# Attention of a decoder step on eight cores: cache units at even distances, and the last block's transposes and copies in other places

**Trace summary.** The page is one execution under the profiler, slowest core; times in us unless marked ns, Lnnn a source line. Parts: engine busy times, 40 slices in busy tenths (PEclk is TensorE's granted clock), DMA queues, the critical chain, the costliest instruction groups (busy, mean ns, idle before and its releaser), DMA issues.

```text
span 3035.2 us, 48897 instructions; the slowest of 8 cores (3010.3 to 3035.2 us)
## 1 busy us (share of the span) xinstructions
PE 2803.3 (92%) x17584; PEld 1612.7 (53%) x17584; DVE 1638.7 (54%) x3147; ACT 982.5 (32%) x2065; POOL 189.1 (6%) x351
## 2 busy tenths in 40 slices
PE   3899998898999999998979999999889999999896
PEld 2655555544555555554456555554455555555543
DVE  2544586454656455564545347764546545556454
ACT  2411232453322022235523103245522312223452
POOL 0000001001000000000100000100100000000000
PEclk9899999998999999999989999999999999999998
DMA  9032344346312332283561213434632221326356
GB/s 223 3 71 54 50 79 77 64 81 114 56 29 36 49 50 49 50 105 66 98 132 36 43 32 74 84 63 85 109 65 46 39 49 39 67 49 79 69 108 159
DMA packets 79178, 214.71 MB, mean 71 GB/s; under 512 B 18944, under 2 KB 24192, under 8 KB 78752
## 3 DMA queue, kind: packets, MB, share of 16 engines
q0 software_dynamic: 48384, 173.04, 34.3%
q1 hardware_dynamic: 30560, 38.55, 4.9%
HBM read 364.95 MB, written 21.73 MB: 127 GB/s over the span
## 4 chain that ended last, share of the span: by engine, by line
PE 80%; DVE 7%; DMA 5%; ACT 4%; issue 3%; SPq 0%; DVEq 0%; POOL 0%; ACTq 0%; POOLq 0%
PE PSA L298 70%; PE PSA L364 2%; DMA WB<-w_in_c 2%; PE PSA L278 2%; PE PSA L488 2%; ACT YA L752 2%; DMA XP<-x 2%; DVE SCR L927 1%; DMA SCR<-cv 1%; DVE H L829 1%; PE PSA L467 1%; PE PSA L479 1%; ACT SQ L616 1%; DVE NM L1079 1%; PE PSA L504 1%
## 5 line engine op out<-in xcount | busy, mean ns | idle before, releaser
L298 PE MATMUL PSA<-H,WB 128*128 128x512 bf16 (+2 forms) x10240 | 1876.5, 343 | 29.8 <-DMA WB<-w_in_c 11.2
L298 PEld LDWEIGHTS PSA<-H,WB 128*128 128x128 bf16 x10240 | 1006.9, 99 | 843.7 <-issue 83.7
L298 PE MATMUL PSA<-YA,WB 128*128 128x512 bf16 (+2 forms) x2560 | 460.2, 338 | 1.9 <-DMA WB<-w_out_c 1.6
L840 DVE TENSOR_TENSOR XP<-PSA,XP 128x512 f32<-128x512 f32 (+2 forms) x480 | 277.2, 585 | 331.9 <-PE PSA L298 331.8
L601 ACT ACTIVATE SCR<-PSA 128x512 f32<-128x512 f32 (+5 forms) x320 | 164.7, 515 | 641.8 <-PE PSA L298 632.8
L298 PEld LDWEIGHTS PSA<-YA,WB 128*128 128x128 bf16 x2560 | 250.1, 98 | 200.7 <-issue 3.3
L601 ACT ACTIVATE YA<-PSA 128x512 bf16<-128x512 f32 (+2 forms) x400 | 202.9, 513 | 438.0 <-PE PSA L298 438.0
L616 ACT ACTIVATE SQ<-XP 128x1024 bf16<-128x1024 f32 (+2 forms) x180 | 158.1, 888 | 365.9 <-DVE XP L840 292.2
L1048 DVE SCALAR_TENSOR_TENSOR SCR<-SCR,GV 128x512 f32<-128x512 f32 (+1 forms) x320 | 205.9, 643 | 92.8 <-ACT SCR L601 75.5
L829 DVE SCALAR_TENSOR_TENSOR H<-XP,GV,RS 128x512 bf16<-128x512 f32 (+2 forms) x320 | 186.8, 641 | 68.1 <-ACT RS L631 68.1
L1027 DVE TENSOR_TENSOR SCR<-PSA,SCR 128x512 f32<-128x512 f32 (+2 forms) x160 | 94.0, 588 | 181.1 <-PE PSA L298 180.4
(11 more groups left out here) (98 smaller groups left out, 1510.2 us busy)
## 6 DMA issues: line engine op xcount, KB each, us to landing
SCR<-ck POOLq DMA_DIRECT2D x64, 512.0 KB, 5.9
SCR<-cv POOLq DMA_DIRECT2D x64, 512.0 KB, 7.5
WB<-w_in_c POOLq DMA_DIRECT2D x64, 512.0 KB, 9.4
WB<-w_in_ab POOLq DMA_DIRECT2D x40, 512.0 KB, 10.8
WB<-w_out_ab POOLq DMA_DIRECT2D x16, 512.0 KB, 7.5
WB<-w_k POOLq DMA_DIRECT2D x16, 512.0 KB, 6.8
WB<-w_v POOLq DMA_DIRECT2D x16, 512.0 KB, 10.1
WB<-w_q POOLq DMA_DIRECT2D x16, 512.0 KB, 14.2
```

Of the source, the lines that this page charges most:

```text
L298: mm = pe.matmul(PSA[:, k, 0:n], lhsT=wv[:, kc, c0:c0 + 128], rhs=src[:, kc], start=(kc == 0), stop=(kc == nk - 1))
L840: dve.tensor_tensor(out=XP[:, fc, cols(b)], in0=PSA[:, k, 0:BLK[b][1]], in1=XP[:, fc, cols(b)], op=ALU.add).then_inc(*T.sig("dve_done", "r ...
```

**Starting point.**

- time, median of 3 (lowest to highest): 3037.43 us (3036.08 to 3040.46)
- profiled execution: its own time, and span in the trace: 3036.78 us, 3035.2 us
- cores' spans: 3010.3 to 3035.2 us
- TensorE matmuls busy: 2803.3 us (92%)
- VectorE, ScalarE busy: 1638.7 us (54%), 982.5 us (32%)
- chain that ended last: TensorE 80%, VectorE 7%, DMA 5%, ScalarE 4%, issue 3%

**Task.**

```python
def cross_attend(h, k, v, w_q, w_o):
    b, L, _ = h.shape
    q = (h @ w_q).reshape(b, L, XA_HEADS, XA_HD)
    s = jnp.einsum('blhd,bmhd->bhlm', q, k).astype(jnp.float32) * (XA_HD ** -0.5)
    p = jax.nn.softmax(s, axis=-1).astype(v.dtype)
    o = jnp.einsum('bhlm,bmhd->blhd', p, v).reshape(b, L, D_MODEL)
    return o @ w_o
...
    xp = xp + cross_attend(rms_norm(xp, norm_xattn_g[i]), kp, vp, w_q[i], w_o[i])
    xs = xs + cross_attend(rms_norm(xs, norm_xattn_g[i]), cache_mem_k[i], cache_mem_v[i], w_q[i], w_o[i])
```

**Patch.** The cache units are placed anew among the other work of TensorE. The two transposes of the last prompt block (number 3) move from the head of that block into the output projection of block 2, behind features 5 and 7, with their copies on VectorE. In block 3, VectorE's copies of `pv` come ahead of the scalings of block 2, which now stand between the residuals; ScalarE computes the norm of block 2 behind its copies, and TensorE does the pending sums of squares behind the `pv` products. In block 1 the transposes of the sample weights move from feature 5 to feature 3, and the copy to `PPAD` with them.

```diff
@@ -526,41 +526,41 @@
                     q_proj(i, dc, 4, wq)
                 for ti in tiles(4):
                     scores(i, ti)
+                k = 0
                 for dc in range(8):
                     q_proj(i, dc, 0, wq)
                     if dc in (4, 5):
                         p_transpose(i, tiles(4)[dc - 4])
+                    if dc % 2:
+                        cache(i, k)
+                        k += 1
                 for tl, ti in enumerate(tiles(0)):
                     scores(i, ti)
                     pv(i, 2 * tl, 4)
                     pv(i, 2 * tl + 1, 4)
-                cache(i, 0)
-                cache(i, 1)
+                    if tl % 2:
+                        cache(i, k)
+                        k += 1
                 wo = [weights() for _ in range(4)]
-                k = 2
                 for b in range(4):
-                    for dc in range(8):
-                        if b < 3:
+                    if b < 3:
+                        for dc in range(8):
                             q_proj(i, dc, b + 1, wq)
-                        if dc < len(tiles(b)):
-                            p_transpose(i, tiles(b)[dc])
-                        if b < 3 and dc % 2:
-                            cache(i, k)
-                            k += 1
+                            if dc < len(tiles(b)):
+                                p_transpose(i, tiles(b)[dc])
+                            if dc % 2 and (b != 1 or dc < 4):
+                                cache(i, k)
+                                k += 1
                     if b == 2:
                         for u in wq:
                             release(u)
+                    for dc in range(8):
+                        pv(i, dc, b)
+                        if b == 3 and dc % 4 == 3:
+                            cache(i, k)
+                            k += 1
                     if b == 3:
                         flush()
-                        cache(i, k)
-                        cache(i, k + 1)
-                        k += 2
-                    for dc in range(8):
-                        pv(i, dc, b)
-                    if b == 1:
-                        cache(i, k)
-                        cache(i, k + 1)
-                        k += 2
                     for fc in range(8):
                         if b < 3 and fc % 2 == 0 and fc // 2 < len(tiles(b + 1)):
                             scores(i, tiles(b + 1)[fc // 2])
@@ -568,11 +568,13 @@
                             q.wait_ge(*T.at("o", i, 6, b))
                             q.wait_ge(*T.at("o", i, 7, b))
                         out_feature("o out", i, n, wo, h_block(b), fc, b)
-                        if (b in (0, 2) and fc % 2) or (b == 3 and fc < 6):
+                        if (b in (0, 2) and fc % 2) or (b == 1 and fc > 5) or (b == 3 and fc < 4):
                             cache(i, k)
                             k += 1
-                        if b == 1 and fc == 5:
+                        if b == 1 and fc == 3:
                             sample_transpose(i, "sp")
+                        if b == 2 and fc in (5, 7):
+                            p_transpose(i, tiles(3)[fc // 2 - 2])
                 sample_transpose(i, "so")
                 q.wait_ge(*T.at("so back", i))
                 for fc in range(8):
@@ -787,10 +789,10 @@
                             q_copy(i, dc, b + 1)
                             if dc == 2 and b:
                                 norm_rs(n, b - 1)
-                    else:
-                        norm_rs(n, 2)
                     for dc in range(0, 8, 2):
                         o_copy(i, dc, b)
+                    if b == 3:
+                        norm_rs(n, 2)
                     for tl in range(4):
                         if b < 3 and tl < len(tiles(b + 1)):
                             exp(i, tiles(b + 1)[tl])
@@ -1120,10 +1122,11 @@
                     o_copy(i, 2 * tl + 1, 4)
                     p_norm(i, ti)
                 for b in range(4):
-                    for ti in tiles(b):
-                        pt_copy(i, ti)
-                    if b:
-                        h_all(n, b - 1)
+                    if b < 3:
+                        for ti in tiles(b):
+                            pt_copy(i, ti)
+                        if b:
+                            h_all(n, b - 1)
                     for dc in range(1, 8, 2):
                         o_copy(i, dc, b)
                     for tl in range(4):
@@ -1141,14 +1144,19 @@
                             q.wait_ge(*T.at("s inverse", i))
                             dve.tensor_scalar(out=SPB[:], in0=SE[:], scalar1=SN[:, 2:3], scalar2=None, op0=ALU.mult).then_inc(
                                 *T.sig("dve_done", "sp", i))
-                        residual("o out", i, 2 * tl, b)
-                        residual("o out", i, 2 * tl + 1, b)
-                    if b == 1:
-                        k = T.bank.get(("sp transpose", i), 0)
-                        q.wait_ge(*T.at("sp transpose", i))
-                        dve.tensor_copy(out=PPAD[:, :, 0:256:17].rearrange("p (h m) s -> p h m s", h=4),
-                                        in_=bankb(k)[:, 0:256].rearrange("p (m h x) -> p h m x", m=2, h=4)[:, :, :, 0:NS]).then_inc(
-                            *T.sig("dve_done", "p pad", i))
+                        for fc in (2 * tl, 2 * tl + 1):
+                            residual("o out", i, fc, b)
+                            if b == 2 and fc in (5, 7):
+                                pt_copy(i, tiles(3)[fc // 2 - 2])
+                            if b == 3 and 2 <= fc < 6:
+                                h_chunk(n, 2, 2 * (fc - 2))
+                                h_chunk(n, 2, 2 * (fc - 2) + 1)
+                        if b == 1 and tl == 1:
+                            k = T.bank.get(("sp transpose", i), 0)
+                            q.wait_ge(*T.at("sp transpose", i))
+                            dve.tensor_copy(out=PPAD[:, :, 0:256:17].rearrange("p (h m) s -> p h m s", h=4),
+                                            in_=bankb(k)[:, 0:256].rearrange("p (m h x) -> p h m x", m=2, h=4)[:, :, :, 0:NS]).then_inc(
+                                *T.sig("dve_done", "p pad", i))
                 k = T.bank.get(("so transpose", i), 0)
                 q.wait_ge(*T.at("so transpose", i))
                 dve.tensor_copy(out=H[:, :, SEQ:NT].rearrange("p (h c) s -> p h c s", h=4),
```

**Effect.** Change in run time: -1.5%.

The changed kernel takes 2996.1 us (lowest 2993.07) against 3038.94 us for the kernel before beside it: a ratio of 0.9852, with a 95% interval of 0.9832 to 0.9873, so about 45 us less. Medians in this document include executions that were disturbed; the ratios leave those out, and the text goes by the ratios and by the profiled executions.

A forecast was written before the change was run, and what follows sets the result against it. TensorE was taken to set the pace, with its attention waits to be won: 20.7 + 3 - 4 + 10 + 7.2 - 8 = 29 us, counted as 23. Predicted 3014 us, range 3000 to 3030.

The forecast's parts named there:

- the size of the spacing: Value cache units, four layers: even spacing leaves half of TensorE's 21.2 us of cache waits, 10 us gained.
- a wait of 20.7 us for VectorE's copies: Block 3's attention: with VectorE's copies ahead of block 2's scalings, TensorE's 20.7 us wait for output copies goes.
- 3 for the clock: Block 3, eight products behind the removed wait: their slow clock put at 0.8 us a layer, 3 us gained.
- 4 back: Moved block 3 transposes: a wait of about 1 us a layer stays for the last transposed copy, 4 us lost.
- The wait of 5.17 us: Block 3: the seventh pv product finds no bank for 5.17 us while VectorE runs block 2's eight scalings.
- a gain of 7.2 and a cost of 8 us: Block 1: earlier sample copy removes a 7.2 us bank wait; transposes behind the fourth feature cost 2 us a layer, 8 us.
- Taking 29 us down to 23: Whole sum: the terms give 29 us, counted as 23 because some will reappear as other waits.
- The way to no gain that was named: Sample transposes stall TensorE 3 us a layer, clock falls, cache units wait as before: returns some 20 us, ends at 3034 us.

**Why the time fell by more than was forecast.**

The main cause of the measured 45 us is the earlier place of the cache units (the spacing, in short). The other two parts of the change are block 3's edits (its transposes moved into block 2, its copies ahead of block 2's scalings) and the earlier transposes of the sample weights. Kernels with some of these parts show what each does (profiled execution, and the stretch from the first matmul behind block 2's products to TensorE's read of the last unit, as means of the eight cores from the starts in their timelines, us for the four layers):

| changed | ratio, 95% interval | profiled execution | stretch to the last unit |
|---|---|---|---|
| nothing | | 3036.8 us | 46.8, 46.4, 46.0, 44.7 |
| block 3's edits | 0.9964 (0.9928 to 0.9999) | 3032.1 us | 47.6, 46.1, 45.3, 38.3 |
| sample transposes | 0.9952 (0.9919 to 0.9984) | 3030.9 us | 47.8, 46.5, 45.3, 45.2 |
| both of these, units at their old places | 0.9927 (0.9895 to 0.9958) | 3022.3 us | 47.6, 46.2, 45.0, 38.3 |
| sample transposes and spacing | 0.9813 (0.9727 to 0.9899) | 3000.0 us | 38.8, 37.7, 36.4, 40.8 |
| everything | 0.9852 (0.9832 to 0.9873) | 2994.6 us | 39.3, 37.9, 36.3, 32.6 |

Putting the units in their new places, and nothing else, brings 28 us with block 3's edits (3022.3 to 2994.6) and 31 without them (3030.9 to 3000.0); by the ratios it is about 23 us with them. The spacing uses the earlier sample transposes, since value units now stand behind features 6 and 7 of block 1, and it wasn't run without them. In the first three layers the stretch to the last unit is 45 to 48 us with and without block 3's edits, and 36 to 39 us with the spacing, again with and without them: the loads set its length.

How the spacing works is seen in when the DMA engines work. For the kernel before, the stretch from block 2's output projection on and the stretch of block 3, in the second layer (core 0; stretch, its length, busy us of TensorE, its weight loads, VectorE, ScalarE and GpSimd, granted clock, DMA share, GB/s):

```profile
1480.00:1502.00 22.00, 21.54 (x158) 10.01 (x156) 11.62 (x20) 11.12 (x27) 3.18 (x6) 1.00 0.75 129
1502.00:1528.00 26.00, 13.31 (x114) 7.28 (x112) 9.36 (x18) 3.90 (x9) 3.18 (x6) 0.70 0.92 158
```

and the same two stretches of the kernel after:

```profile
1488.00:1508.00 20.00, 19.59 (x134) 9.23 (x132) 10.95 (x20) 9.71 (x25) 2.97 (x6) 1.00 1.04 164
1508.00:1527.00 19.00, 9.42 (x102) 5.61 (x103) 6.50 (x13) 4.90 (x9) 1.78 (x4) 0.81 0.86 152
```

Before, the DMA share is 0.75 while TensorE is busy with block 2, and 0.92 in block 3, where TensorE is busy half of the time. Each load waits until TensorE has read the unit four places earlier; with the units read two places earlier, the loads run at a share of 1.04 behind block 2's matmuls. Six unit loads are issued in the whole stretch instead of eight. The time from block 3's first product to the read of the last unit shrinks from 25.6 to 17.5 us. The last unit's load is issued 23.6 us after the start of block 2's projection instead of 34.9 (core 0, GpSimd's last issue for the layer, before):

```profile
1515.44 0.53 POOL L1237 DMA_DIRECT2D SCR<-cv  x1 [1.29 <-PE PSA L508]
```

and after:

```profile
1511.83 0.53 POOL L1245 DMA_DIRECT2D SCR<-cv  x1 [0.25 <-PE PSA L278]
```

with that projection starting at 1480.5 and 1488.2 us. TensorE uses that unit 12.0 and 14.3 us after its issue. Issuing the last load early isn't enough by itself: with the spacing but block 3 as before it is issued 30.0 us after that start in this layer, 6.4 us later than with the whole change, and the unit is read no later (37.7 and 37.9 us, means of the cores). Only in the last layer, where no weights of a next layer are loaded, does the read follow (40.8 and 32.6 us). The Trainium skill, "DMA: Bandwidth & Descriptors", section "Issuing engines are not separate DMA queues", says that transfers end up on the same 16 DMA engines whichever engine issues them. The trace agrees: from 1480 to 1540 us of the same core in the kernel after, GpSimd's queue took 74.1% and SyncE's 17.8% of the time of one set of 16 engines, together not more than one set has. So the next layer's loads, which stand between these units, take their share of the same time.

Point by point:

- The step that failed is the size of the spacing. It was counted at 10 us, by halving TensorE's waits for units of the value cache in the kernel before, and it brought 23 us by the ratios (28 by the profiled executions). Those waits were no measure of it: they are 26.8 us after the change and were 23.0 before, as means of the cores. Against the same kernel without the spacing they fell from 41.2 to 26.8 us.
- The second failed step went the other way and hid part of the first. Block 3's edits were counted at some 20 us (a wait of 20.7 us for VectorE's copies, 3 for the clock, 4 back). The wait did go, but the forecast took the wait for VectorE and the wait for loads as separate terms, though they fill the same time. With the wait gone and the units in their old places, waits for value units rose from 23.0 to 40.3 us as a mean of the cores, and only 11 us were won; on top of the other two edits it was 3 to 5. (The wait of 5.17 us stands in front of the eighth product, not the seventh: 14 matmuls, two a product, run ahead of it. The sum doesn't change by this.)
- The sample transposes were put at a gain of 7.2 and a cost of 8 us, so at nothing. Alone they gave a ratio of 0.9952 (0.9919 to 0.9984), 15 us, since a wait of 2.6 us a layer took the place of three.
- The clock was put at 0.8 us a layer, 3 us in all, by looking at one feature behind one wait. That feature was read rightly, but TensorE's busy time for the same matmuls fell by 17 us. Most of it came with the spacing: as means of the four cores whose traces are complete in every run, busy time was 2796.1 us before, 2791.8 with block 3's edits alone, 2793.4 with the sample transposes alone, 2791.2 with both and 2777.6 with the spacing too. So the spacing brought some 14 us of shorter waits for units and some 14 us of faster matmuls; other waits took a few back.
- Taking 29 us down to 23 because some waits would reappear was right in kind and wrong in sum. They did reappear, 9.3 us at the sample transposes and 3.8 at the last transposed copy, but the 8 and the 4 us given back had covered them.
- The way to no gain that was named was a stall at the sample transposes with a fallen clock behind it, and units that wait as before. All three came in part: the stall is 2.1 to 2.4 us a layer, the eight matmuls of the feature behind it take 3.2 to 3.7 us instead of 1.89 on all cores in the first layer and on some in the others, and the units' waits are no smaller. The time fell all the same, since the loads end earlier.

What stays open is how much of the wait for the last unit in the first three layers, still up to 6.2 us, the next layer's weight loads cause; no run left them out.

**What to carry to other kernels.**

A wait that stands ahead of data still in flight is partly time that the data needs: before its length is counted as a gain, look for when the next loads land. Shorten the wait alone and the loads alone, and see which of the two the end follows. In a ring of load buffers the reads set when loads start, so moving the consumers of a unit forward in the busy engine's order is a way to use DMA engines that stand idle behind matmuls. Count a wait of TensorE with the slow matmuls behind it, summed over every place where a shape takes twice its usual time, and on more than one core.

**What the runs showed of the hardware.**

The length of a short wait didn't tell whether the clock falls. In the last layer of the kernel before, waits of 1.73 and 0.57 us with 1.03 us of matmuls between them stand in front of the same eight matmuls on all six cores whose traces hold every record. The eight took 3.55 us on core 3 and 1.89 us on the other five. After the change a single wait of 2.39 us stands there; behind it they took 1.89 us on five of the six and 2.52 us on one in the last layer, and 3.2 to 3.4 us on all six in the first. The granted clock on core 3, last layer, before and after (the third column from the end):

```profile
2941.00:2945.00 4.00, 3.73 (x10) 1.41 (x11) 1.87 (x4) 2.99 (x9) 0.00 (x0) 0.57 0.03 4
```

```profile
2903.00:2913.00 10.00, 9.96 (x62) 5.17 (x62) 5.65 (x10) 6.90 (x20) 0.53 (x1) 1.00 0.01 2
```

So one core's row says little about what a short wait costs. Behind the wait of 5.2 us in block 3 all cores agree: the first feature took 1.86 to 1.87 us on all eight, in every layer. And 22 extra matmuls a layer whose results nobody reads, put where TensorE had that wait, held the clock at 1.00, and the feature took 1.03 us on all cores, without making the kernel measurably faster (ratio 0.9976, 0.9945 to 1.0007):

```profile
2987.00:3000.00 13.00, 11.90 (x102) 6.51 (x100) 8.40 (x16) 2.23 (x6) 1.31 (x3) 1.00 1.03 255
```
